# LayerNorm statistics, normalize and transposes spread over neighbouring token tiles

**Profile.** The page is one execution under the profiler, slowest core; times in us unless marked ns, Lnnn a source line. Parts: engine busy times, 40 slices in busy tenths (PEclk is TensorE's granted clock), DMA queues, the critical chain, the costliest instruction groups (busy, mean ns, idle before and its releaser), DMA issues.

```text
span 1904.4 us, 18436 instructions; the slowest of 8 cores (1871.5 to 1904.4 us)
## 1 busy us (share of the span) xinstructions
PE 1479.4 (78%) x6772; PEld 681.6 (36%) x6772; DVE 833.8 (44%) x1221; ACT 280.1 (15%) x492; POOL 72.3 (4%) x74
## 2 busy tenths in 40 slices
PE   0345277877887849846689999999999999999951
PEld 0113133423333434323334444444444444444420
DVE  0100023447500763432568164462826436273588
ACT  0002401234210410134410101101010010101000
POOL 1000000000000000000000000000000000000000
PEclk9966689978988968977889999999999999999976
DMA  9899548897788085400561835626283561634112
GB/s 179 154 156 168 166 62 122 117 144 105 116 125 140 1 181 152 66 1 5 84 101 32 132 45 91 87 37 108 33 128 49 88 89 23 111 45 89 67 67 88
DMA packets 128376, 178.71 MB, mean 94 GB/s; under 512 B 2592, under 2 KB 111904, under 8 KB 126752
## 3 DMA queue, kind: packets, MB, share of 16 engines
q0 software_dynamic: 114144, 140.94, 49.7%
q1 hardware_dynamic: 14144, 36.59, 5.7%
HBM read 310.07 MB, written 8.39 MB: 167 GB/s over the span
## 4 chain that ended last, share of the span: by engine, by line
PE 63%; DMA 14%; DVE 12%; issue 5%; ACT 4%; SPq 2%; DVEq 0%; ACTq 0%; POOLq 0%
PE ps L311 60%; DMA regW<-w_ada 5%; DMA regW<-w_in 4%; DVE regD L652 2%; SPq L290 2%; DMA regC<-xT 2%; DVE regA L661 2%; DVE regW L556 1%; DMA regD<-ln_bT 1%; PE ps L641 1%; ACT regW L300 1%; DVE regD L757 1%; ACT regC L300 1%; PE ps L319 1%; ACT regB L300 1%
## 5 line engine op out<-in xcount | busy, mean ns | idle before, releaser
L311 PE MATMUL ps<-regW,regB 128*128 128x512 bf16 x2048 | 454.6, 385 | 44.8 <-DVE regD L757 22.2
L311 PE MATMUL ps<-regC,regW 128*128 128x512 bf16 (+1 forms) x2080 | 450.6, 380 | 8.8 <-ACT regC L300 8.8
L311 PEld LDWEIGHTS ps<-regW,regB 128*128 128x128 bf16 x2048 | 202.1, 99 | 297.3 <-issue 64.6
L311 PEld LDWEIGHTS ps<-regC,regW 128*128 128x128 bf16 x2080 | 205.0, 99 | 252.6 <-issue 10.3
L311 PE MATMUL ps<-regW,regC 128*128 128x512 bf16 (+1 forms) x672 | 167.0, 415 | 120.6 <-DVE regC L384 70.3
L311 PE MATMUL ps<-regW,regA 128*128 128x512 bf16 x752 | 184.4, 403 | 71.0 <-ACT regA L300 35.0
L728 DVE TENSOR_TENSOR regB<-regD 128x512 bf16<-128x512 f32 x128 | 88.3, 692 | 332.8 <-ACT regD L300 332.8
L757 DVE TENSOR_TENSOR regD<-ps,regD 128x512 f32<-128x512 f32 x256 | 176.9, 691 | 78.2 <-PE ps L311 78.2
L300 ACT ACTIVATE regD<-ps 128x512 f32<-128x512 f32 x128 | 76.6, 599 | 773.5 <-PE ps L311 743.4
L762 DVE TENSOR_TENSOR regA<-regA,regD 128x512 f32<-128x512 f32 x224 | 155.1, 692 | 25.8 <-DVE regD L757 3.2
L311 PEld LDWEIGHTS ps<-regW,regC 128*128 128x128 bf16 x672 | 71.1, 107 | 210.9 <-issue 151.3
(11 more groups left out here) (70 smaller groups left out, 693.1 us busy)
## 6 DMA issues: line engine op xcount, KB each, us to landing
regW<-w_ff POOLq DMA_DIRECT2D x32, 2048.0 KB, 18.4
regW<-w_ada POOLq DMA_DIRECT2D x24, 2048.0 KB, 35.0
regW<-w_in POOLq DMA_DIRECT2D x7, 2048.0 KB, 18.6
regC<-xT SPq DMA_DIRECT2D x16, 640.0 KB, 6.3
regW<-w_out POOLq DMA_DIRECT2D x4, 2048.0 KB, 27.6
regA<-x_tm SPq DMA_DIRECT2D x4, 2048.0 KB, 32.8
y<-regA SPq DMA_DIRECT2D x8, 1024.0 KB, 3.9
regB<-ctxT SPq DMA_DIRECT2D x1, 2048.0 KB, 20.3
```

Of the source, the lines that this page charges most:

```text
L311: ins = te.matmul(ps_ap, lhsT=l, rhs=r, start=(i == 0), stop=(i == n - 1))
```

**Starting point.**

- median of 3 runs: 1904.82 us (1903.71 to 1909.32)
- profiled execution, its span: 1906.23 us, 1904.4 us
- busy TensorE / VectorE / ScalarE: 1479.4 / 833.8 / 280.1 us
- 805 to 905 us: granted TensorE clock: 0.79 to 0.80
- 740 to 785 us, the projection alone: granted clock: 1.00
- 1780 to 1893 us: VectorE, TensorE busy: 99.22, 63.44 of 113 us
- normalize on ScalarE, 128x2048, bf16 from f32: 2105 ns (8 times)
- L661, L663 on VectorE, 128x2048 f32: 2349, 2353 ns (16 times each)

**Computes.**

```python
def layer_norm(x, g, b):
    mu = jnp.mean(xf, axis=-1, keepdims=True)
    var = jnp.mean(jnp.square(xf - mu), axis=-1, keepdims=True)
    y = (xf - mu) * lax.rsqrt(var + LN_EPS)
    return y * g + b
...
mix = latent_mixer(h, ...)                       # ends with the projection @ w_out
x = layer_norm(ALPHA * x + mod[:, 2] * mix, ln1_g, ln1_b)
ff = squared_relu_mlp(modulate(x, mod[:, 3], mod[:, 4]), w_ff1, w_ff2)
x = layer_norm(ALPHA * x + mod[:, 5] * ff, ln2_g, ln2_b)
```

**Change tried.** The statistics are cut in two functions: `ln_stats_a` ends with the square root, `ln_stats_b` is the reciprocal. The normalize moves from ScalarE to one VectorE operation (`ln1_zb`), and the transposes with their evictions stand alone (`ln1_tr`). In the projection loop, tile t's statistics are followed by the reciprocal and normalize of t-1 and the transposes of t-2; the transposes of the last tile stand ahead of the MLP's first matmul group. In the last MLP pass the reciprocal, the rest of the second LayerNorm and the store of t-1 follow the statistics of t.

```diff
-        def ln_stats(t):
+        def ln_stats_a(t):
...
             act(mv.ap[:, 3:4], mv.ap[:, 2:3], AF.Sqrt, [mv], [mv])
+            return mv
+
+        def ln_stats_b(t):
+            mv = MV[t % 8]
             vec(lambda e: e.reciprocal(out=mv.ap[:, 4:5], in_=mv.ap[:, 3:4]), [mv], [mv])
             return mv
...
-        def ln1_apply(t):
+        def ln1_zb(t):
             mv = MV[t % 8]
             zb = ZB[t % 2]
-            vec(lambda e: e.tensor_scalar(out=mv.ap[:, 5:6], in0=mv.ap[:, 0:1], scalar1=mv.ap[:, 4:5], scalar2=-1.0, op0=ALU.mult, op1=ALU.mult), [mv], [mv])
-            act(zb.ap, Xrow(t), AF.Identity, X[t] + [mv], [zb], bias=mv.ap[:, 5:6], scale=mv.ap[:, 4:5])
+            vec(lambda e: e.tensor_scalar(out=zb.ap, in0=Xrow(t), scalar1=mv.ap[:, 0:1], scalar2=mv.ap[:, 4:5], op0=ALU.subtract, op1=ALU.mult),
+                X[t] + [mv], [zb])
+
+        def ln1_tr(t):
+            zb = ZB[t % 2]
             for i in range(2):
...
         for t in range(NT):
             wout_group(Wl[0], 2, t)
             wout_group(Wl[1], 3, t)
-            ln_stats(t)
+            ln_stats_a(t)
             if t >= 1:
-                ln1_apply(t - 1)
-        ln1_apply(NT - 1)
+                ln_stats_b(t - 1)
+                ln1_zb(t - 1)
+            if t >= 2:
+                ln1_tr(t - 2)
+        ln_stats_b(NT - 1)
+        ln1_zb(NT - 1)
+        ln1_tr(NT - 2)
...
+        def ln2_finish(t):
+            mv = ln_stats_b(t)
+            ln_apply(t, mv, LN2G, LN2B)
+            dma("sync", y[t * 128:(t + 1) * 128, :], Xrow(t), "out", "group", reads=X[t])
...
                         for m in range(4):
+                            if gi == 0:
+                                ln1_tr(NT - 1)
                             ffn1_group(W1[jj], jj, m, tg)
...
                 if p == 7:
-                    mv = ln_stats(t)
-                    ln_apply(t, mv, LN2G, LN2B)
-                    dma("sync", y[t * 128:(t + 1) * 128, :], Xrow(t), "out", "group", reads=X[t])
+                    ln_stats_a(t)
+                    if t >= 1:
+                        ln2_finish(t - 1)
+        ln2_finish(NT - 1)
```

More of the change, by code:

```diff
@@ L655, in ln_stats @@
             act(mv.ap[:, 3:4], mv.ap[:, 2:3], AF.Sqrt, [mv], [mv])
+            return mv
+        def ln_stats_b(t):
+            mv = MV[t % 8]
             vec(lambda e: e.reciprocal(out=mv.ap[:, 4:5], in_=mv.ap[:, 3:4]), [mv], [mv])
             return mv
+        def ln_stats(t):
+            ln_stats_a(t)
+            return ln_stats_b(t)
         def ln_apply(t, mv, G, Bb, eng="vector"):
```

**Outcome.** Change in run time: -3.5%.

The changed kernel took 1838.58 us (median of ten executions), against 1908.24 us for the kernel before on the same chips. Two of these ten and three of those fell in a slower state of the chip (2026 us and more); the others took 1838.6 and 1906.1 us in the mean: 67.5 us less (3.5%), a ratio of 0.9646, 95% interval 0.9619 to 0.9673. 1852 us had been forecast, and the range, 1843 to 1861 us, was missed by 4.4 us. The profiled execution took 1840.69 us, its span on core 6 was 1839.0 us.

A forecast was written before the change was run, and what follows sets the result against it. A dependence loop set 18.2 us per projection tile; afterwards the busiest engine would, at about 9.4 us. From 1904.8 us: minus 53 (loop), plus 3 (lag at its end), minus 3 (last stage) = 1852 us, range 1843 to 1861.

The forecast's parts named there:

- The main cause: Projection loop: TensorE's 66.0 us of waits, from the normalize standing behind the next tile's statistics, should nearly vanish.
- the price of the normalize: Projection loop: the normalize on VectorE would cost 2.35 us, like the table's other 2048-column operations.
- 9.4 us per tile: Projection loop: VectorE's work per tile, taken as the new period against 18.2 us, giving back 53 us over six tiles.
- the gaps between VectorE's operations: Projection loop: some 0.6 us of gaps per tile, counted within VectorE's 9.4 us.
- The prediction's 9.5 us for TensorE: Projection loop: 7.6 us of matmuls plus 1.9 us of transposes per tile at the low clock, less if it recovers.
- The sign of the lag at the loop's end: Behind the projection loop: ScalarE's three remaining tiles of evictions before the first MLP eviction would cost 3 us.
- The last stage: Last MLP pass: the reciprocal's wait for the square root goes, 0.4 us each, about 3 us over eight tiles.

**Why the prediction was wrong: right mechanism, three terms mis-sized.**

**The main cause, which was forecast.** In the kernel before, TensorE stood still because the normalize of one tile was queued, its bias on VectorE and itself on ScalarE, behind the statistics and the square root of the next tile, and these wait for that tile's matmuls. The change took this wait away: 66.0 us of idle time ahead of the transposes came down to 7.1 us, and the period of a tile from 18.2 to 7.98 us. Of these 10.2 us about 8.3 are the wait (66.0 us in eight); most of the rest is TensorE's own work, which runs faster at the clock that came back. Two runs of the transposes one tile behind show that the order is the cause. With the normalize still behind the next tile's statistics, though on VectorE, the kernel took 1891.0 us and the transposes waited 49.1 us. With the normalize ahead of the next tile's operations, the kernel took 1838.5 us, as fast as the changed kernel at 1838.6 us. The second tile of lag is one way to take the wait out of the order, not the gain itself: against the early normalize with one tile of lag it saves 4.2 us in the loop and costs 5.6 us behind it. Nor is the gain the move of the normalize from ScalarE to VectorE: with ScalarE doing it and the transposes two tiles behind, the kernel took 1841.4 us.

**The step that failed: the price of the normalize, and so the period.** The prediction gave VectorE 9.4 us per tile, and the loop 6 x (18.2 - 9.4) = 53 us. The trace shows a period of 7.98 us, and from the first tile's statistics to the last's 54.8 us instead of 116.4: 61.6 us. About 1.0 us of the difference per tile is the normalize itself: it was priced at the 2.35 us of the other operations on 2048 columns, and took 1.34 us. Those others combine two tensors; the normalize reads one, and its two other operands are one column each. Written with a second tensor operand, the same normalize took 2.35 us, the period was 9.0 us and the kernel 1847.6 us, inside the range that was forecast. The other 0.4 us are the gaps between VectorE's operations: 0.6 us were added, and in the run at a period of 9.0 us the operations make 4 x 0.69 + 3.08 + 0.26 + 0.15 + 0.16 + 2.35 = 8.76 us, which leaves 0.23 us.

In the Trainium skill, "VectorE: DVE Perf Modes", section "The perf-mode tier table", `tensor_scalar` on fp32 in SBUF runs in the 2x mode (1227 ns for 2048 elements) and `tensor_tensor` on fp32 in the 1x mode (2293 ns). The traces agree in kind: 1346 ns for the normalize, a `tensor_scalar` that writes bf16, and 2349 ns for the operations with two tensors, which are `scalar_tensor_tensor`.

**TensorE had to be fast enough as well, and was.** The prediction's 9.5 us for TensorE were taken at the low clock of the stage with its waits, "less if the clock recovers", and stood above the 9.4 us that its sum used as the period. It did: over 40 us of the loop the granted clock went from 0.78 with TensorE busy for 23.1 us to 1.00 with 39.6 us, and with the transposes one tile behind and their waits back (6.93 us a tile) it was 0.81. The transposes fell from 1.87 to 1.05 us. This is why the cheaper normalize could be turned into time at all: at 9.5 us TensorE would have set the period. As it came out the two engines are even: VectorE takes 7.98 us, and TensorE 7.96 us (8.99 us less a wait of 1.03 us, in the run with the 2.35 us normalize). That they meet so closely is luck; a still cheaper normalize would have given no more.

**The sign of the lag at the loop's end.** The prediction took off 3 us because ScalarE still had three tiles to evict behind the loop. It had: one block of 16.88 us. But before the change the same stretch held two tiles' evictions of 5.7 us each and two normalizes of 2.1 and 2.2 us on ScalarE. From the last tile's statistics to the first residual row of the MLP it took 23.83 us before and 21.99 us after: 1.8 us gained, not 3 lost. With the normalize put back on ScalarE and the lag kept, this stretch took 26.34 us, 2.5 us more than before: the lag does cost about what was taken off, and what the term left out is that ScalarE no longer normalizes, which gives back 4.4 us.

**The last stage** was right in kind and nearly in size: 0.4 us per tile forecast, 14.69 - 14.24 = 0.45 us measured; with the second LayerNorm unsplit again a tile took 14.68 us.

In sum, on the core that both traces were compared on: 8.6 us more than forecast in the loop, 4.8 at its end, 1.5 behind it. These make 14.9 us; by the mean times the gain lay 67.5 - 53 = 14.5 us above the forecast. The 2.3 us that this core gained ahead of the loop are no part of it: that stretch moved by -6.5 to +9.1 us on the eight cores.

**What to carry to other kernels.**

In a loop over tiles where engines feed each other, look at what stands ahead of the awaited operation in its own engine's queue: if it is the next tile's work, the engines run in turn, and moving either the awaited operation ahead or its consumer one tile back takes the wait away. The second way is paid for behind the loop, where one tile more is left to do. After that the period is that of the busiest engine, so price each operation that changes engines by its own form (the instruction, and how many tensors it reads) and price TensorE at both clock levels. A term for a lag at the loop's end must count what left the engine as well as what came.

**What the runs showed of the hardware.**

A VectorE operation on 128x2048 fp32 with one tensor operand and two columns as scalars took 1.34 us. Written as a `scalar_tensor_tensor`, with the second column given as a tensor operand that repeats it, the same work took 2.35 us, as much as the `scalar_tensor_tensor` operations that read two real tensors (2349 ns). In this form, one column read again and again costs as much as a full tensor.
